# Two last down products taken expert by expert, and gate products that wait for half of the slots

## The edit

The second loads of the down product of the last batch of layers 1 and 2 are taken expert by expert: wait for the load of one expert, its products for both halves of the columns, then the next expert. In every layer the wait for the second half of the slots ahead of the gate products is replaced by a wait for each half ahead of the products that read it.

```diff
--- before.py
+++ after.py
@@ -1329,6 +1329,7 @@
 
     batch = side_by_side(q, s.per)
     for half in range(2):
+        c.pe.wait_ge(*c.slots_in.of(s.m, q, half))
         rows = [tensor_load(c, c.weights.first(name, s.m, e, half)) for e in batch]
         for j in range(len(rows[0])):
             for e, (k, w) in zip(batch, [r[j] for r in rows]):
@@ -1348,7 +1349,8 @@
 def tensor_down(c, s, q):
 
     batch = side_by_side(q, s.per)
-    for load in range(2):
+    one_by_one = s.m > 0 and q == s.n - 1
+    for load in range(1 if one_by_one else 2):
         rows = [tensor_load(c, c.weights.first("down", s.m, e, load)) for e in batch]
         for half in range(2):
             cs = slice(half * 512, (half + 1) * 512)
@@ -1360,6 +1362,22 @@
                         last.then_inc(c.used, 1)
             if half == 0 and load == 1:
                 last.then_inc(*c.first_half.next(s.m, q))
+    if one_by_one:
+        tensor_last_down(c, s, q, batch)
+
+
+def tensor_last_down(c, s, q, batch):
+
+    for e in batch:
+        rows, r = tensor_load(c, c.weights.first("down", s.m, e, 1)), rows_of(s, e)
+        for half in range(2):
+            for j, (_, w) in enumerate(rows):
+                f = len(rows) + j
+                last = mm(c, c.psum[r, DOWN[half], :], s.hiddenT[:, f, r], w[:, half * 512:(half + 1) * 512],
+                          False, f == KF - 1)
+            if half == 0 and e == batch[-1]:
+                last.then_inc(*c.first_half.next(s.m, q))
+        last.then_inc(c.used, 1)
 
 
 def tensor_pick(c, s, q):
@@ -1390,7 +1408,6 @@
     gathered = 0
     for q in range(n + 2):
         if q < n:
-            pe.wait_ge(*c.slots_in.of(m, q, 1))
             if q >= 1:
                 pe.wait_ge(*c.pick_kept.of(m, q - 1))
             tensor_halves(c, s, "gate", q, tensor_wide(c, s, GATE, q))
```

## The computation

```python
def expert_choice_moe(h, w_router, w_gate, w_up, w_down):     # w_gate, w_up (16, 1024, 512), w_down (16, 512, 1024)
    cap = EC_CAPACITY_FACTOR * S // N_EXPERTS_2               # 2 * 256 / 16 = 32
    affinity = jax.nn.softmax((h @ w_router).astype(jnp.float32), axis=-1)
    gate, idx = lax.top_k(jnp.swapaxes(affinity, 1, 2), cap)
    x_in = jax.vmap(lambda hb, ib: hb[ib])(h, idx)
    a = jnp.einsum('becd,edf->becf', x_in, w_gate)
    u = jnp.einsum('becd,edf->becf', x_in, w_up)
    y = jnp.einsum('becf,efd->becd', jax.nn.silu(a) * u, w_down)
    y = y * gate[..., None].astype(y.dtype)
    return jax.vmap(lambda ib, yb: jnp.zeros((S, D), yb.dtype).at[ib.reshape(-1)].add(yb.reshape(-1, D)))(idx, y)
```

## The kernel as it stood

| what | before |
|---|---|
| time, median of 3 | 1427.86 us (1427.41 to 1430.11) |
| profiled execution: its time, its span | 1427.58 us, 1426.2 us |
| granted TensorE clock, mean | 0.943 |
| TensorE busy | 1244.2 us, 87% of the span |
| DMA of weights | 460.52 MB in queue 1, 80.6% of 16 engines' span |
| chain that ended last | PE 37%, issue 33%, DMA 19%, DVE 4% |

### One profiled run, no edit

How to read it: one execution, slowest core, us unless ns; L and a number is a source line. 1 busy time by engine, 2 the same in 40 slices (tenths; PEclk the granted TensorE clock), 3 DMA queues, 4 the chain that set the end, 5 groups by cost and what they waited for, 6 DMA issues and landing times.

```text
span 1426.2 us, 16008 instructions
## 1 busy us (share of the span) xinstructions
PE 1244.2 (87%) x6660; PEld 670.6 (47%) x6660; DVE 390.5 (27%) x979; ACT 226.8 (16%) x467; POOL 65.5 (5%) x119
## 2 busy tenths in 40 slices
PE   6999999999999999989999987666599999966555
PEld 5886644444445444445565553221146666422111
DVE  1792412111211121131562332010036334210002
ACT  3022200110111011021350120000014313000001
POOL 0000000000000000000320100000013200000000
PEclk9999999999999999989999999777899999988887
DMA  8953689999999999998503279999995144899995
GB/s 269 390 212 143 236 327 417 422 421 421 421 421 421 421 421 420 421 389 326 177 2 118 91 309 422 421 421 422 418 394 223 33 145 181 352 422 420 422 422 242
DMA packets 89350, 462.63 MB, mean 324 GB/s; under 512 B 13578, under 2 KB 15804, under 8 KB 39612
## 3 DMA queue, kind: packets, MB, share of 16 engines
q1 hardware_dynamic: 88988, 460.52, 80.6%
q10 hardware_dynamic: 288, 1.05, 0.2%
HBM read 460.49 MB, written 1.05 MB: 324 GB/s over the span
## 4 chain that ended last, share of the span: by engine, by line
PE 37%; issue 33%; DMA 19%; DVE 4%; SPq 4%; ACT 2%; POOL 1%; POOLq 0%; DVEq 0%; ACTq 0%
PE psum L625 34%; DMA weight_ring<-w_down 6%; DMA weight_ring<-w_up 5%; DMA weight_ring<-w_gate 4%; SPq L561 3%; DMA moe_spare_slot<-w_down 2%; DMA squares<-w_down 2%; PE psum L1797 1%; ACT columns L755 1%; PE psum L705 1%; PE psum L735 1%; POOL l_head_stats L2341 1%; ACT normed_rows L2265 0%; DVE r_affinityT L2633 0%; DVE r_top L2632 0%
## 5 line engine op out<-in xcount | busy, mean ns | idle before, releaser
L625 PE MATMUL psum<-weight_ring,moe_slots 128*64 128x512 f32 (+1 forms) x1664 | 336.8, 661 | 52.9 <-DMA weight_ring<-w_up 33.0
L625 PEld LDWEIGHTS psum<-weight_ring,moe_slots 128*64 128x64 f32 (+1 forms) x1664 | 98.7, 133 | 234.8 <-issue 230.3
L625 PE MATMUL psum<-weight_ring,moe_hiddenT 128*64 128x512 f32 (+1 forms) x744 | 160.6, 653 | 37.7 <-DMA moe_spare_slot<-w_down 20.7
L625 PE MATMUL psum<-weight_ring,columns 128*128 128x512 f32 (+2 forms) x416 | 151.0, 521 | 0.7 <-ACT columns L755 0.7
L625 PE MATMUL psum<-columns,weight_ring 128*128 128x256 f32 x576 | 128.6, 385 | 3.5 <-ACT columns L755 3.5
L625 PEld LDWEIGHTS psum<-columns,weight_ring 128*128 128x128 f32 x576 | 111.0, 194 | 19.8 <-issue 2.4
L1499 ACT ACTIVATE slots_out_high<-psum,moe_slot_weight 128x512 fp32r<-128x512 f32 x48 | 32.9, 687 | 526.9 <-PE psum L625 526.9
L1459 DVE TENSOR_TENSOR moe_gated<-moe_gated,psum 128x512 f32<-128x512 f32 x24 | 25.1, 1044 | 321.2 <-PE psum L625 321.2
L625 PEld LDWEIGHTS psum<-weight_ring,columns 128*128 128x128 f32 x416 | 76.2, 193 | 70.1 <-issue 68.0
L625 PEld LDWEIGHTS psum<-weight_ring,moe_hiddenT 128*64 128x64 f32 (+1 forms) x744 | 46.0, 133 | 121.4 <-issue 118.3
L625 PE MATMUL psum<-moe_pick,normed_rows 128*128 128x128 f32 x768 | 94.4, 283 | 4.6 <-DVE moe_pick L1427 4.6
(11 more groups left out here) (274 smaller groups left out, 1221.3 us busy)
## 6 DMA issues: line engine op xcount, KB each, us to landing
weight_ring<-w SPq DMA_DIRECT2D x155, 1024.0 KB, 17.9
weight_ring<-w_up SPq DMA_DIRECT2D x64, 1024.0 KB, 23.8
weight_ring<-w_down SPq DMA_DIRECT2D x42, 1024.0 KB, 26.4
weight_ring<-w_gate SPq DMA_DIRECT2D x40, 1024.0 KB, 26.1
weight_ring<-w_in SPq DMA_DIRECT2D x18, 1024.0 KB, 14.2
moe_spare_slot<-w SPq DMA_DIRECT2D x18, 1024.0 KB, 17.9
moe_spare_slot<-w_down SPq DMA_DIRECT2D x15, 1024.0 KB, 26.6
squares<-w SPq DMA_DIRECT2D x9, 1024.0 KB, 19.7
```

The costliest lines, as they stand in the source:

```text
L625: return c.pe.matmul(o, lhsT, rhs, start=start, stop=stop)
```

## On the chip

About level: a run takes 0.39% less time than it did.

| what | before | changed |
|---|---|---|
| time, median | 1427.86 us (1427.41 to 1430.11) | 1421.90 us (1420.99 to 1424.76) |
| ratio of the changed kernel to the kernel before | | 0.9961, 95% interval 0.9946 to 0.9976 |
| profiled execution: its time, its span | 1427.58 us, 1426.2 us | 1424.76 us, 1423.5 us |
| granted TensorE clock, mean | 0.943 | 0.944 |

The change makes the kernel faster by 0.39% (0.24% to 0.54%), that is 5.6 us (3.4 to 7.7 us) of 1428 us. The prediction was 1430.8 us, a slower kernel.

The account below looks back on a forecast made before the run. In layers 1 and 2 loads set the pace: down products lose 2.3 and 1.9 us, gates gain 1.9 us, so 2.3 us slower (4.9 us without boundary overlap). It took 2.9 us: 1430.8 us, range 1428.4 to 1433.4 us.

Parts of the forecast that it names:

- The wait of 0.78 us ahead of a layer's first gate products: First batch of a layer: the wait for the second half of the slots goes, 0.78 us gained in layers 1 and 2.
- 1.9 us was predicted: Gate products' waits, all layers: 0.78 us gained in each of layers 1 and 2, perhaps 0.3 us in layer 0.
- only 0.3 us: Layer 0's gate products: perhaps 0.3 us gained, as the long stream of loads may hide the wait.
- a clock that fell during the idle time: Layer 2's end: eight rounds would need 3.4 us; the rest of the 5.34 us is the clock.
- 29 rounds: Last down products, expert by expert: neighbours overlap by one instruction, leaving about 29 rounds of 0.43 us, 12.5 us.
- the prediction's seven rounds, 3.0 us: Last down products: an added expert's cost when neighbours overlap by one instruction only, within about 12.5 us for all four.
- the prediction's sum: Whole kernel: 2.3 + 1.9 - 1.9 = 2.3 us slower with full overlap, 4.9 us without; 2.9 us taken.
- 2.3 us behind: Layer 2's down products: from 1404.3 us they end at 1416.8 us against 1414.5 us, 2.3 us later.
- 1.9 us lost: Layer 1's down products: the old ones took 5.82 us, so about 1.9 us later, and the next layer waits.
- its strongest way to be wrong: Neighbouring experts overlap by several instructions: down products lose only 0.5 us a layer, gates gain 2 us, giving 1426.9 us.

## Afterwards

### Why the prediction was wrong

What it got right. In layer 2 TensorE idles for 4.64 us until the last load of the last batch (in layer 1 for 6.36 us), and the 5.34 us that follow are longer than eight rounds at the full clock because of the clock. (A round is four instructions side by side, one per expert, 0.43 us at the full clock.) The second loads come one after another, so that the early experts' products fill the pause: in the changed kernel only layer 2's last expert still waits, for 0.15 us until 1408.20 us. The products then run at the full clock. The wait of 0.78 us ahead of a layer's first gate products goes: with that alone the kernel took 1425.67 us against 1428.22 us, ratio 0.9989 (0.9979 to 1.0), a gain of 1.6 us (0 to 3.0) where 1.9 us was predicted. The interval reaches 1, but the traces show the gain. For layer 0 the prediction took only 0.3 us, as the loads might hide the rest; they hide nothing there, and 0.85 us was gained (449.19 us instead of 450.04 us from the start of the layer's first gather to the start of its last scatter instruction).

When the clock fell was read too simply: "a clock that fell during the idle time". In layer 1 it did (0.50 from 1031 to 1033 us, ahead of the products at 1033.11 us), but in layer 2 the granted clock was still 1.00 to the end of the pause and fell after the products had begun. The kernel before, in the last microsecond of the pause and just after its end (stretch and length, busy us of the five engines, granted clock, DMA share, GB/s):

```profile
1408.00:1409.00 1.00, 0.00 (x0) 0.00 (x0) 0.00 (x0) 0.00 (x0) 0.00 (x0) 1.00 0.04 16
...
1409.50:1410.00 0.50, 0.50 (x8) 0.26 (x4) 0.00 (x0) 0.00 (x0) 0.00 (x0) 0.50 0.00 0
```

This doesn't change the sum, as the products after the pause paid for it either way.

The step that failed is the price of taking the experts one by one: "At a boundary the next expert's first instruction can run beside the last one of the expert before, which leaves about 29 rounds of 0.43 us, 12.5 us". Neighbouring experts overlap by four of their eight instructions, not by one, and the four experts take 20 rounds, 8.6 us. The weight loads count it. In the changed kernel's layer 1, five stretches of four rounds each (columns: stretch, its length, busy us and instructions of PE and PEld, then DVE, ACT, POOL, granted clock, DMA share, GB/s):

```profile
1028.60:1030.36 1.76, 1.76 (x8) 0.44 (x4) 0.00 (x0) 0.00 (x0) 0.00 (x0) 1.00 1.03 428
1030.36:1032.08 1.72, 1.72 (x9) 0.53 (x8) 0.00 (x0) 0.00 (x0) 0.00 (x0) 1.00 0.97 391
1032.08:1033.82 1.74, 1.74 (x10) 0.53 (x8) 0.00 (x0) 0.00 (x0) 0.00 (x0) 1.00 1.01 380
1033.82:1035.54 1.72, 1.72 (x10) 0.53 (x8) 0.00 (x0) 0.00 (x0) 0.00 (x0) 1.00 1.06 388
1035.54:1037.55 2.01, 2.01 (x7) 0.42 (x4) 0.75 (x1) 0.69 (x1) 0.00 (x0) 1.00 1.08 392
```

Four weight loads (the first expert alone), then eight, eight and eight (two experts at a time), then four (the last expert alone): 32 in 20 rounds. An added expert costs four rounds, 1.7 us, and its load comes 2.5 us after the one before (four were issued over 10.09 us), so TensorE keeps up; at the prediction's seven rounds, 3.0 us, it would have fallen behind.

Put into the prediction's sum, 20 rounds from 1404.3 us, where the first loads' products end, end at 1412.9 us, and eight rounds at the full clock after the last load (1409.1 us) at about 1412.7 us. Either is some 1.7 us ahead of the 1414.5 us of before, where 2.3 us behind had been forecast; 1.9 us ahead was measured. In layer 1 the forecast was 1.9 us lost, and 1.85 us were gained. That swing of about 8 us is nearly the whole of the miss of 8.9 us (1430.8 us forecast, 1421.9 us measured). The prediction named this overlap as its strongest way to be wrong, but still priced it as a loss of 0.5 us a layer: it did not work out that with the pause filled the last products run at the full clock. The two ends lie so close that either can come last. In layer 1 of the changed kernel the first loads' products ran at a granted clock of 0.66 and took 5.03 us (3.64 us at 1.00 before):

```profile
1023.57:1028.60 5.03, 5.03 (x32) 1.67 (x33) 0.00 (x0) 0.00 (x0) 0.00 (x0) 0.66 1.01 422
```

There TensorE waited for none of the second loads, and the 20 rounds set the end; in layer 2 the last load set it, after a wait of 0.15 us.

The main cause of the measured gain is therefore the clock after the last load, not the products taken out of the tail. After the last load there are eight rounds before and after the change: four experts side by side share them, one expert alone needs them all. With the down product's part alone the kernel gained 4.4 us (ratio 0.9969, 0.9956 to 0.9982). With the old side-by-side order, and TensorE merely kept busy with products of constants until the last load, it gained 3.6 us (0.9975, 0.9964 to 0.9986); the 32 instructions after the last load took 3.64 to 3.76 us at a granted clock of 1.00, instead of 5.34 to 5.82 us at 0.64 to 0.68. And with the expert-by-expert order but the pause kept, it lost 12.4 us (1.0087, 1.0064 to 1.011). The order by itself costs time; it pays only because it fills the pause. The two parts, 4.4 and 1.6 us, add up to 6.0 us, beside 5.6 us (3.4 to 7.7) for the whole change (0.9961, 0.9946 to 0.9976).

What stays open: whether expert by expert gains anything beyond the clock (4.4 against 3.6 us, with intervals that overlap), and why the overlap is four. Four is also the number of an expert's products for one half of the columns, and no run changed that number.

### What to carry to other kernels

Where TensorE pauses ahead of the last products of a stage, the price is not only the pause but also the lower clock behind it, here 1.7 to 2.1 us each time. Filling the pause, with early parts of the real work or with products of constants, took it back here, even with an order that is slower by itself. When an order is priced, find first what ends last in the new order: here the last load plus one expert's rounds, or all rounds since the first loads' products, whichever is later (1412.7 and 1412.9 us by the sum). Groups of products for different columns of the array, issued one group after another, should be priced by the overlap that a trace shows. A long stream of loads doesn't hide a wait of TensorE where TensorE is busy all the time as well: in layer 0 the wait of 0.78 us was gained in full.

### What the runs showed of the hardware

Instructions for another group of 32 columns start while up to four earlier ones of the group before are still to run: 32 instructions of four experts, issued eight by eight, took 20 rounds of 0.43 us. The Trainium skill, "TensorE: Matmul & The Clock Gate", section "The mechanism", says of products packed into the array that they start and end in program order, "strict FIFO, no reordering". By that rule the second expert's first could start no earlier than the first expert's last, which is the prediction's 29 rounds, at least 12.5 us. The trace disagrees: after a pause all 32 took 10.83 and 10.50 us, part of it at the lower clock. The Trainium skill, "TensorEngine Tiling (Array Packing)", section "Key Properties", says that different tiles can load weights and multiply in parallel; with that the trace agrees (eight weight loads in 1.72 us in which TensorE multiplied throughout, four when an expert is alone).

The clock can fall after a pause as well as in it: at layer 2's end the granted clock was 1.00 through 4.64 us without products and 0.50 within half a microsecond of their start. In every profile with the pause kept (the kernel before, the gate's part alone, and the order alone) the products behind it ran at a granted clock of 0.62 to 0.84, in both layers; in every profile with the pause filled they ran at 1.00.
